# First projections of a two-layer backbone: block products in both layers, modulation blocks split between them, sums by POOL

## The chip, the cores and the metric

The kernel runs on one core of a Trainium2 chip, as one program. The metric is the device time of one execution in microseconds. PE is the matrix engine, DVE the vector engine, ACT the scalar engine, POOL the GpSimd engine, SP the engine that issues most of the DMAs. DVE and POOL names in the rows are followed by the kernel's line.

## What is computed

The reference is a backbone of two layers over 256 context tokens and 256 tokens (T = 512, D = 1024), in float32. Cut to what this change touches, one layer begins with

```python
mod_x = (s_c @ w_ada[l] + b_ada[l])[:, None, :]        # 6 D values from c
mod_c = s_cctx @ w_ada[l] + b_ada[l]                   # the same from c_ctx
hx = rms_norm(x, norm1_g[l]) * (1 + scx1) + shx1
hc = rms_norm(ctx, norm1_g[l]) * (1 + scc1) + shc1
px = hx @ w_in[l]
pc = hc @ w_in[l]
```

and goes on with three branches on the columns of px and pc (a recurrent scan, attention, an mLSTM), their merge, and a mixture of experts with 64 routed experts. The projection `h @ w_in` takes 40 tiles of 128 columns of its output here; the gate columns are computed elsewhere. The modulation has 12 blocks of 512 values for each layer, 24 in all: blocks 0 to 3 of a layer (shift and scale) are wanted for h ahead of that layer's projection, blocks 4 to 11 behind it.

## The kernel before

**Stages.** The program runs stage by stage: start (or, for layer 1, the combination of the first layer's experts), first projection, attention, mLSTM, the recurrent branch in three stages, merge, norm and routing, experts. A stage is a block in which each engine has its own instruction list; engines meet at semaphores, and at the end of a stage.

**First projection, layer 0** (`stage_projection`, L519). h lies in SBUF as 8 chunks of 128 rows by 512 tokens. w_in comes in 10 blocks of 2 MB into a ring of two. A block gives 4 tiles; for blocks 0 to 7 a tile is weights as stationary operand and h as moving one (features on the partitions), for blocks 8 and 9 the other way round (tokens on the partitions). Each tile is 8 matmuls of 128x512 accumulated in one of 6 PSUM banks (L599, L602); ACT copies it to its home (`pr`, `pn`, `vna`, `vml`; L628, L630) and so frees the bank. Beside this, the stage computes 20 modulation blocks: all but the first four of layer 0. SP loads one 2 MB block each into a ring of three. DVE sums it over its 8 chunks for both vectors: 2 multiplies (L657), then 14 multiply-adds (L659) of 128x512 from SBUF into `mod_acc`. PE sums over the partitions with 8 small matmul calls (`modulate`, L580), ACT copies the row out, PE transposes it (`turn`, L589), DVE adds the bias (L208, `finish`).

**First projection, layer 1** (`stage_projection_by_seven`). Two neighbouring tiles are one "pair": the product of a 2x2 block matrix (two column tiles by two halves of D) with a 2x2 block matrix (two halves of D by two halves of the tokens), done with seven block products instead of eight. Each product is 4 matmuls of 128x256 into one of 8 banks. Four of the operands are sums and differences of blocks: `right_sums` over h once (4 additions of 128x1024), `left_sums` for each pair (4 additions of 128x512), all on DVE. Products 1 and 2 take no sums; the order is p1, p2, p6, p7, p4, p5, p3. ACT copies p1 to SBUF, DVE adds the others up into the two tiles (L897 to L911, seven additions). Tiles that are wanted for the second half of the tokens alone ("late": 15 of them) stay single tiles of 8 matmuls over 256 columns, tile 15 a single tile over all 512 (L824). So a stage has 12 pairs and 16 single tiles. No modulation is computed here.

`units` is the list of pairs and single tiles in PE's order; in what follows unit numbers are not used, blocks are. The order of all engines' work is written out by hand, and each engine takes its instructions in that order.

Of the kernel before, what the change touches and what calls it, by code (L numbers as in the profile page):

```python
# [20 lines left out]
P = 128  # L21
D = 1024
KD = D // P
# [498 lines left out]
def stage_projection(nc, k, l, h, pr, pn, vna, vml):  # L522

    NBLK, NB = 10, 6
    ada = ADA_BLOCKS if l == 0 else []
    NA = len(ada)

    late = {R_T + c for c in range(KC)} | {GD_T} | {16 + t for t in (*range(NQ_T, NQ_T + 4), MQ_T, MQ_T + 1, *range(MO_T, MO_T + 4))}

    def first(n):  # L530
        return CTX if l == DEPTH - 1 and n in late else 0

    tile_done, tile_out, h_saved, ada0, ada1, ada2, zeroed, ada_summed, ada_done, ada_out, ada_turned, ada_mod = k.signals(
        "win_tile", "win_out", "h_saved", "ada_in0", "ada_in1", "ada_in2", "ada_zeroed",
        "ada_summed", "ada_block", "ada_row", "ada_turned", "ada_mod")
    win_in, ada_in, ring = k.win_in, (ada0, ada1, ada2), k.win_ring
    with ExitStack() as ctx:
        ps = ctx.enter_context(nc.psum_tensor(f"win_ps{l}", [P, NB, 512], F32))
        psA = ctx.enter_context(nc.psum_tensor(f"win_psA{l}", [P, 512], F32))
        psT = ctx.enter_context(nc.psum_tensor(f"win_psT{l}", [P, 512], F32))  # L540
        if NA:
            aring = ctx.enter_context(nc.sbuf_tensor("ada_ring2", [P, 3, KD, 512], F32))
            row = ctx.enter_context(nc.sbuf_tensor("mod_row2", [P, 2, P], F32))
            acc = ctx.enter_context(nc.sbuf_tensor("mod_acc", [P, 2, 2, 512], F32))
            pick = ctx.enter_context(nc.sbuf_tensor("mod_pick", [P, 3], F32))
        with nc.Block(no_gpsimd_drain=True) as block:

            @block.sync
            def _(sp):
                def load_ada(a):  # L550
# [6 lines left out]
                sp.dma_start(k.d_h, h[:]).then_inc(h_saved.sem, 16)  # L557
                load_ada(0)
                load_ada(1)
                for j in range(2, NBLK):  # L560
                    load_ada(2 * j - 2)
                    sp.wait_ge(tile_done.sem, tile_done.at(4 * (j - 1)))
                    load_projection(sp, k, l, j)
                    load_ada(2 * j - 1)
                for a in range(2 * NBLK - 2, NA):
                    load_ada(a)
                sp.wait_ge(h_saved.sem, h_saved.at(16))

            @block.tensor
            def _(pe):  # L570
                def modulate(a):
                    if a == 0:
                        pe.wait_ge(zeroed.sem, zeroed.at(1))
                    pe.wait_ge(ada_summed.sem, ada_summed.at(a + 1))
                    if a:

                        pe.wait_ge(ada_out.sem, ada_out.at(a))
                    for s in range(2):
                        for g in range(4):
                            last = pe.matmul(psA[32 * g:32 * g + 2, 0:P], pick[:, 1 - s:3 - s],  # L580
                                             acc[:, a % 2, s, g * P:(g + 1) * P], start=s == 0, stop=s == 1)
                    last.then_inc(ada_done.sem, 1)

                def turn(a):
                    pe.wait_ge(ada_out.sem, ada_out.at(a + 1))
                    if a:

                        pe.wait_ge(ada_mod.sem, ada_mod.at(a))
                    pe.transpose(psT[:, 0:P], row[:, a % 2], k.cst("ident")).then_inc(ada_turned.sem, 1)  # L589

                for j in range(NBLK):
                    pe.wait_ge(win_in[j % 2].sem, win_in[j % 2].at(j // 2 * 16 + 16))
                    for m in range(4):
                        n = 4 * j + m
                        if n >= NB:
                            pe.wait_ge(tile_out.sem, tile_out.at(n - NB + 1))
                        for c in range(KD):
                            if j < 8:
                                last = pe.matmul(ps[:, n % NB, first(n):T], ring[:, j % 2, c, m * P:(m + 1) * P],  # L599
                                                 h[:, c, first(n):T], start=c == 0, stop=c == KD - 1)  # L600
                            else:
                                last = pe.matmul(ps[:, n % NB], h[:, c, m * P:(m + 1) * P], ring[:, j % 2, c],  # L602
                                                 start=c == 0, stop=c == KD - 1)
                        last.then_inc(tile_done.sem, 1)
                        if NA and m % 2:
                            a = 2 * j + m // 2
                            if a > 1:
                                turn(a - 2)
                            if a:
                                modulate(a - 1)  # L610
                if NA:
                    turn(NA - 2)
                    modulate(NA - 1)
                    turn(NA - 1)

            @block.scalar
            def _(act):
                def row_out(a):
                    act.wait_ge(ada_done.sem, ada_done.at(a + 1))
                    if a >= 2:  # L620
                        act.wait_ge(ada_turned.sem, ada_turned.at(a - 1))
                    act.activation(row[:, a % 2], psA[:, 0:P], ACT.Copy).then_inc(ada_out.sem, 1)

                for n in range(4 * NBLK):
                    act.wait_ge(tile_done.sem, tile_done.at(n + 1))
                    if n < 36:
                        dst = (pr if n < 16 else pn if n < 32 else vna)[:, n % (16 if n < 32 else 4), first(n):T]
                        act.activation(dst, ps[:, n % NB, first(n):T], ACT.Copy).then_inc(tile_out.sem, 1)  # L628
                    else:
                        act.activation(vml[:, n % 4, :, 0:P], ps[:, n % NB].rearrange("p (h v) -> p h v", h=ML_HEADS),  # L630
                                       ACT.Copy).then_inc(tile_out.sem, 1)
# [86 lines left out]
def stage_projection_by_seven(nc, k, l, h, pr, pn, vna, vml):  # L718

    NBLK, NB = 10, 8
# [2840 lines left out]
```

## Time and profile before

| | us |
|---|---|
| runs, median of 3 | 2582.93 |
| runs, lowest and highest | 2571.88, 2588.47 |
| profiled execution, its own time | 2580.42 |
| profiled execution, span | 2578.6 |
| first projection, layer 0 (in the profile) | 43.1 to 339.1 |
| first projection, layer 1 (in the profile) | 1503.6 to 1711.1 |

The span reaches from the first to the last instruction of the profiled execution; its own time holds 1.8 us more, which lie around the span. All times of rows are microseconds from the start of the span. A matmul in float32 is recorded as two records, so 8 matmuls are x16. In a row of a timeline that covers several instructions, the second number is the time from the first one's start to the last one's end. Records of following matmuls overlap, so their cost is read from start to start.

### The profile page before, as it was taken

Reading aid. Unit: us, or ns where it says so; the run is one execution under the profiler, and the core shown is the slowest. Engines: PE = TensorE matmul, PEld = TensorE weight load, DVE = VectorE, ACT = ScalarE, POOL = GpSimd, SP = SyncE. Lnnn points to the kernel's source line nnn. Section 1 sums busy time; section 2 is a strip of 40 time slices with the busy share of each in tenths; the row PEclk is TensorE's granted clock in tenths of the full one; section 3 lists DMA queues with packets and bytes.
Section 4 is the critical chain, followed back from the end, with each engine's and each line's share of the span. In section 5 each row is a group of like instructions: output and inputs, shape, how many; then the busy total and the mean of one; then the engine's idle time right before and its main releaser. Section 6 shows DMA issues by size and latency. Waiting matters only on the chain. (4 is left out here: it accounts for less than half of the span.)

```text
span 2578.6 us, 46003 instructions
## 1 busy us (share of the span) xinstructions
PE 2268.9 (88%) x18482; PEld 1498.1 (58%) x18482; DVE 1163.6 (45%) x2585; ACT 691.8 (27%) x1554; POOL 393.3 (15%) x465
## 2 busy tenths in 40 slices
PE   6999989888889998899989689999888888888885
PEld 3444455548754444466656578877657876655453
DVE  3877765586642114542211563344676532531113
ACT  2111155454441002132222110025454431222220
POOL 0000000035610001132221000000134500222210
PEclk8999999989999998999999889999889998898997
DMA  9455401110025103799997733222210053899994
GB/s 381 196 209 236 175 34 43 64 60 4 4 106 205 73 0 127 282 405 396 375 354 279 320 124 123 99 74 94 95 40 4 4 191 116 339 415 380 383 378 165
DMA packets 80356, 474.20 MB, mean 184 GB/s; under 512 B 17296, under 2 KB 29200, under 8 KB 51728
## 3 DMA queue, kind: packets, MB, share of 16 engines
q1 hardware_dynamic: 55280, 419.82, 41.4%
q0 software_dynamic: 24864, 51.43, 5.3%
q8 instruction: 148, 2.42, 0.4%
q14 instruction: 64, 0.52, 0.1%
HBM read 439.99 MB, written 61.08 MB: 194 GB/s over the span
## 5 line engine op out<-in xcount | busy, mean ns | idle before, releaser
L2879 PE MATMUL xp_psG<-moe_ring,rt_xt 128*64 128x256 f32 (+1 forms) x2048 | 333.4, 411 | 44.7 <-DMA moe_ring<-in_moe 43.8
L2879 PEld LDWEIGHTS xp_psG<-moe_ring,rt_xt 128*64 128x64 f32 (+1 forms) x2048 | 230.2, 165 | 126.1 <-issue 61.4
L599 PE MATMUL win_ps<-h,win_ring 128*128 128x512 f32 x512 | 226.1, 600 | 5.4 <-PEq L292 5.4
L659 DVE SCALAR_TENSOR_TENSOR mod_acc<-ada_ring,cv_silu,mod_acc 128x512 f32<-128x512 f32 x280 | 197.9, 748 | 10.9 <-issue 0.4
L3136 DVE TENSOR_TENSOR rt_sg<-rt_sg,xp_psG 128x128 f32<-128x128 f32 x84 | 24.1, 287 | 360.7 <-ACT rt_sg L2953 360.7
L599 PEld LDWEIGHTS win_ps<-h,win_ring 128*128 128x128 f32 x512 | 97.0, 192 | 125.4 <-issue 125.4
L2900 PE MATMUL xp_psY<-moe_ring,rt_aT 128*64 128x512 f32 (+1 forms) x512 | 162.0, 602 | 1.6 <-DVE rt_aT L3143 1.6
L1274 POOL MEMSET ml_w<- 128x1536 f32 x4 | 5.4, 1376 | 765.0 <-POOLq L973 765.0
L2190 PE MATMUL sc_ps<-sc_NT,sc_XI 64*64 64x64 f32 x2560 | 108.4, 228 | 9.1 <-DVE sc_XI L2070 4.7
L2947 ACT ACTIVATE rt_xt<-xp_psT 128x512 f32<-128x512 f32 x168 | 91.0, 595 | 93.5 <-PE xp_psT L2864 93.4
L2185 PE MATMUL sc_ps<-sc_XI,sc_NT 64*64 64x64 f32 x2048 | 105.9, 226 | 8.5 <-issue 5.4
L2533 DVE TENSOR_TENSOR mg_gateb<-mg_gateb,mg_psY 128x512 f32<-128x512 f32 (+1 forms) x48 | 26.6, 555 | 190.7 <-PE mg_psY L2490 185.9
L2753 POOL DMA_INDIRECT y_rows<-rt_y,rt_dst x56 | 56.1, 1003 | 315.2 <-PE xp_psT L2864 194.9
L2070 DVE TENSOR_TENSOR sc_XI<-sc_ps,cst 128x256 f32<-128x256 f32 x160 | 67.7, 423 | 76.7 <-PE sc_ps L2190 75.3
L2953 ACT ACTIVATE rt_sg<-xp_psG 128x128 f32<-128x128 f32 x84 | 23.3, 277 | 292.9 <-PE xp_psG L2879 292.9
L2185 PEld LDWEIGHTS sc_ps<-sc_XI,sc_NT 64*64 64x64 f32 x2048 | 83.8, 135 | 19.9 <-issue 12.5
L2864 PEld LDWEIGHTS xp_psT<-cst,rt_xg 128*128 128x128 f32 x512 | 58.4, 143 | 61.3 <-issue 36.1
L2190 PEld LDWEIGHTS sc_ps<-sc_NT,sc_XI 64*64 64x64 f32 x2560 | 85.9, 134 | 11.3 <-DVE sc_XI L2070 6.2
L2900 PEld LDWEIGHTS xp_psY<-moe_ring,rt_aT 128*64 128x64 f32 (+1 forms) x512 | 51.7, 153 | 66.7 <-issue 60.7
L1929 ACT ACTIVATE sc_NT<-sc_ps 128x256 f32<-128x256 f32 x160 | 61.4, 384 | 106.1 <-PE sc_ps L2190 104.3
L2864 PE MATMUL xp_psT<-cst,rt_xg 128*128 128x128 f32 x512 | 70.5, 283 | 18.6 <-DMA rt_xg<-h_rows,rt_tok 18.6
L2504 PE MATMUL mg_psO<-mg_m,mg_wo 128*128 128x512 f32 (+1 forms) x256 | 83.0, 486 | 4.2 <-DVE mg_m L2537 4.2
(534 smaller groups left out, 4282.6 us busy)
## 6 DMA issues: line engine op xcount, KB each, us to landing
moe_ring<-in_moe SPq DMA_DIRECT2D x128, 1536.0 KB, 14.4
ada_ring<-in_ada SPq DMA_DIRECT2D x22, 2048.0 KB, 15.1
win_ring<-in_win SPq DMA_DIRECT2D x20, 2048.0 KB, 7.8
cb_yg<-y_rows SPq DMA_DIRECT2D x16, 1024.0 KB, 11.9
mg_ring<-in_mg SPq DMA_DIRECT2D x16, 768.0 KB, 4.7
mg_wo<-in_wo SPq DMA_DIRECT2D x2, 4096.0 KB, 13.8
pr<-y_rows SPq DMA_DIRECT2D x8, 1024.0 KB, 18.6
ml_gate_ring<-in_mg SPq DMA_DIRECT2D x12, 512.0 KB, 3.8
```

The source lines that it names most:

```text
L599: last = pe.matmul(ps[:, n % NB, first(n):T], ring[:, j % 2, c, m * P:(m + 1) * P], h[:, c, first(n):T], start=c == 0, stop=c == KD - 1)
L659: last = dve.scalar_tensor_tensor(out=acc[:, a % 2, s], in0=aring[:, a % 3, c], scalar=weight, in1=acc[:, a % 2, s], op0=ALU.mult, op1=ALU ...
L1929: act.activation(NT[d][:], psWT[d], ACT.Copy).then_inc(sem[d]["wtout"].sem, 1)
L2070: dve.tensor_tensor(XI[d][:], psW[d], level_mask(d, m), ALU.mult).then_inc(sem[d]["xi"].sem, 1)
L2185: pe.matmul(psW[d][to:to + HD, hp], wt, x, start=True, stop=True)
L2190: last = pe.matmul(out[to:to + HD], x, wt, start=True, stop=True)
L2504: last = pe.matmul(psO[:, m % 2, 0:N], wo[:, c, m * P:(m + 1) * P], mg[:, c, t0:T], start=c == 0, stop=c == KD - 1)
L2753: pool.indirect_dma_start(k.d_y[0:N * TOP_K], bass.IndirectOffsetOnAxis(ap=dst[:, column(u)], axis=0), y_rows[u % OUT], None, bounds_check ...
L2864: last = pe.transpose(psT[:, u % 2, c], xg[u % AHEAD][:, c * P:(c + 1) * P], k.cst("ident"))
L2879: last = pe.matmul(psG[at:at + m, u % 2, 0:2 * P].rearrange("p (q n) -> p q n", q=2), xt[:, u % 2, c, at:at + m], ring[:, slot, c:2 * KD:K ...
L2900: last = pe.matmul(psY[at:at + m, q], aT[:, u % 2, at:at + m], ring[:, slot, 2 * KD + 4 * q:2 * KD + 4 * q + 4], start=True, stop=True)
L2947: last = act.activation(xt[:, u % 2, q * 4:q * 4 + 4], psT[:, u % 2, q * 4:q * 4 + 4], ACT.Copy)
```

## The change

There is one `stage_projection` for both layers now, with 6 banks:

- Both layers use pairs. In layer 0 all 40 tiles go as 20 pairs, in layer 1 tiles 14 and 15 become a pair too (13 pairs, 14 single tiles).
- The modulation blocks are split: 12 (8 of layer 0, blocks 0 to 3 of layer 1) stay in layer 0's projection, 8 (blocks 4 to 11 of layer 1) go to layer 1's.
- DVE takes the chunk sums of the modulation in pieces (one chunk for both vectors) between the additions of a pair, in three portions; only pairs of blocks 0 to 7 carry pieces: 6 each in layer 0 (16 pairs), 8 each in layer 1 (8 of 9 pairs). PE's `modulate` for a block stands behind the unit that follows the one in which DVE ends its sums, `turn` one unit later.
- The modulation ring has two slots instead of three: the place of the token sums (`token`), and `vna` with a part of `vml`. Each block is loaded in two halves of 1 MB.
- `left_sums` of all pairs but the first two, and those over h for blocks 8 and 9, are made by POOL; `right_sums` and the first two stay with DVE.

The core of the diff:

```diff
-    ada = ADA_BLOCKS if l == 0 else []
+    HK = KD // 2
+    ada = [(i, b) for i, b in ADA_BLOCKS if (i == 0 or b < 4) == (l == 0)]
...
     late = {R_T + c for c in range(KC)} | {GD_T} | {16 + t for t in (*range(NQ_T, NQ_T + 4), MQ_T, MQ_T + 1, *range(MO_T, MO_T + 4))}
+    if l < DEPTH - 1:
+        late = set()
...
+    by_weights = [u for u, x in enumerate(units) if x[0] and x[1] < 8]
+    block_end = {x[1]: first_done[u] + (7 if x[0] else 1) for u, x in enumerate(units)}
+    last_unit = {x[1]: u for u, x in enumerate(units)}
+
+    per_unit = -(-NA * KD // len(by_weights))
+    summed_in = [by_weights[(KD * (a + 1) - 1) // per_unit] for a in range(NA)]
...
                 def load_ada(a):
-                    if a < NA:
-                        if a >= 3:
-                            sp.wait_ge(ada_summed.sem, ada_summed.at(a - 2))
-                        sp.dma_start(aring[:, a % 3], k.d_ada[ada[a][0], ada[a][1]].rearrange("p (k n) -> p k n", k=KD)
-                                     ).then_inc(ada_in[a % 3].sem, 16)
+                    if a >= 2:
+                        sp.wait_ge(ada_summed.sem, ada_summed.at(a - 1))
+                    src = k.d_ada[ada[a][0], ada[a][1]].rearrange("p (k n) -> p k n", k=KD)
+                    for i in range(2):
+                        sp.dma_start(halves[a % 2][i], src[:, i * HK:(i + 1) * HK]).then_inc(ada_in[a % 2].sem, 16)
...
+                def free(q):
+                    if q >= NB:
+                        pe.wait_ge(act_out.sem, act_out.at(copies[q - NB]))
+                        pe.wait_ge(dve_out.sem, dve_out.at(adds[q - NB]))
+
+                for u, (pair, j, m) in enumerate(units):
...
+                    for a in range(NA):
+                        if summed_in[a] == u - 2:
+                            turn(a)
+                    for a in range(NA):
+                        if summed_in[a] == u - 1:
+                            modulate(a)
...
+            @block.gpsimd
+            def _(pool):
+                pool.wait_ge(lefts.sem, lefts.at(2))
+                for i in range(2, len(by_weights)):
+                    u = by_weights[i]
+                    j, m = units[u][1:]
+                    pool.wait_ge(win_in[j % 2].sem, win_in[j % 2].at(j // 2 * 16 + 16))
+                    pool.wait_ge(done.sem, done.at(first_done[by_weights[i - 2]] + 7))
+                    left_sums(pool, left[:, i % 2], w_tile(j, m)).then_inc(lefts.sem, 1)
+                    if i == len(by_weights) - 1:
+                        pool.wait_ge(ada_summed.sem, ada_summed.at(NA - 1))
+                        for x in range(2):
+                            left_sums(pool, token[:, x], h_tile(2 * x)).then_inc(tokens.sem, 1)
...
                 right_sums(dve, right, h_part).then_inc(rights.sem, 1)
                 weight_sums(0)
                 weight_sums(1)
-                for i in range(2):
-                    left_sums(dve, token[:, i], h_tile(2 * i)).then_inc(tokens.sem, 1)
...
+                        pieces = [p * per_unit + i for i in range(per_unit)] if j < 8 else []
+                        a, b = len(pieces) // 3, 2 * len(pieces) // 3
...
+                        for i in pieces[:a]:
+                            accumulate(i)
...
+                        for i in pieces[a:b]:
+                            accumulate(i)
...
+                        for i in pieces[b:]:
+                            accumulate(i)
+                        if u == by_weights[-1]:
+                            feature_sums(8)
...
-                        (stage_projection_by_seven if l else stage_projection)(nc, k, l, h, pr, pn, vna, vml)
+                        stage_projection(nc, k, l, h, pr, pn, vna, vml)
```

How the instructions move. First PE in layer 1's projection, from the last pair of block 3 over block 4 (four half tiles) to the first products of block 5; before (L841 are pairs' products, L824 single tiles; ahead of these rows stand tile 14 and tile 15):

```order
L824 MATMUL win_ps<-h_1,win_ring 128x256 x8
L824 MATMUL win_ps<-h_1,win_ring 128x512 x8
L824 MATMUL win_ps<-h_1,win_ring 128x256 x32
L841 MATMUL win_ps<-h_1,win_ring 128x256 x8
L841 MATMUL win_ps<-win_right,win_left 128x256 x8
```

and with the change (L722 are pairs' products, L706 single tiles, L684 `modulate`, L693 `turn`):

```order
L722 MATMUL win_ps<-h_1,win_left 128x256 x4
L693 MATMUL win_psT<-cst,win_row 128x128
L684 MATMUL win_psA<-win_acc,win_pick 2x128 x8
L706 MATMUL win_ps<-h_1,win_ring 128x256 x8
L693 MATMUL win_psT<-cst,win_row 128x128
L684 MATMUL win_psA<-win_acc,win_pick 2x128 x8
L706 MATMUL win_ps<-h_1,win_ring 128x256 x8
L693 MATMUL win_psT<-cst,win_row 128x128
L706 MATMUL win_ps<-h_1,win_ring 128x256 x16
L722 MATMUL win_ps<-h_1,win_ring 128x256 x8
```

A modulation of block sums that DVE ends behind the last pair of block 3 now stands between the first and the second half tile of block 4. Then DVE in the same stage, from its first additions of the first pair to those of the second; before:

```order
L897 TENSOR_TENSOR pr<-win_ps,win_p 128x256
L899 TENSOR_TENSOR win_tmp<-win_ps,win_p 128x256
L901 MEMSET scratch 128x1
L902 TENSOR_TENSOR win_tmp<-win_ps,win_tmp 128x256
L904 TENSOR_TENSOR pr<-win_tmp,win_ps 128x256
L907 TENSOR_TENSOR win_tmp<-win_ps,win_tmp 128x256
L908 TENSOR_TENSOR pr<-win_ps,win_tmp 128x256
L911 TENSOR_TENSOR pr<-win_ps,win_tmp 128x256
L897 TENSOR_TENSOR pr<-win_ps,win_p 128x256
```

and with the change:

```order
L832 TENSOR_TENSOR pr<-win_ps,win_p 128x256
L791 TENSOR_SCALAR win_acc<-win_token,cv_silu 128x512 x2
L793 SCALAR_TENSOR_TENSOR win_acc<-win_token,cv_silu,win_acc 128x512 x2
L836 TENSOR_TENSOR win_tmp<-win_ps,win_p 128x256
L838 MEMSET scratch 128x1
L839 TENSOR_TENSOR win_tmp<-win_ps,win_tmp 128x256
L793 SCALAR_TENSOR_TENSOR win_acc<-win_token,cv_silu,win_acc 128x512 x6
L843 TENSOR_TENSOR pr<-win_tmp,win_ps 128x256
L846 TENSOR_TENSOR win_tmp<-win_ps,win_tmp 128x256
L847 TENSOR_TENSOR pr<-win_ps,win_tmp 128x256
L850 TENSOR_TENSOR pr<-win_ps,win_tmp 128x256
L793 SCALAR_TENSOR_TENSOR win_acc<-win_token,cv_silu,win_acc 128x512 x6
```

Two multiplies and 14 multiply-adds, one whole modulation block, have come between the seven additions of one pair.

## Rows read from the trace of the kernel before

**Rows 1.** The page, busy us (share of the span) and instructions of each engine

```profile
PE 2268.9 (88%) x18482; PEld 1498.1 (58%) x18482; DVE 1163.6 (45%) x2585; ACT 691.8 (27%) x1554; POOL 393.3 (15%) x465
```

**Rows 2.** Windows: us, busy us of engines, PE's granted clock, DMA share, GB/s

```profile
43.00:339.10 296.10, 294.40 (x980) 130.11 (x980) 222.79 (x395) 29.42 (x61) 0.00 (x0) 0.99 0.51 206
1503.60:1711.10 207.50, 206.71 (x928) 177.98 (x928) 76.41 (x153) 10.94 (x28) 0.00 (x0) 0.99 0.24 92
```

**Rows 3.** Who waited for whom, 40 to 345 us: total, times, longest

```profile
DVE mod L208 <- PE win_psT L589: 44.6, 19, 2.6
...
PE win_ps L599 <- PEq L292: 5.4, 1, 5.4
```

**Rows 4.** Timeline of PE, layer 0's projection: start, us, engine, line, what

```profile
102.82 14.00 PE L599 MATMUL win_ps<-h,win_ring 128*128 128x512 f32 x32
116.65 0.27 PE L589 MATMUL win_psT<-cst,mod_row 128*128 128x128 f32 x1
116.86 0.62 PE L580 MATMUL win_psA<-mod_acc,mod_pick 128*2 128x128 f32 x16
```

**Rows 5.** Timeline of PE, layer 1's projection: first pair, then the second

```profile
1520.03 3.62 PE L841 MATMUL win_ps<-h,win_ring 128*128 128x256 f32 x16
...
1532.12 3.19 PE L841 MATMUL win_ps<-h,win_ring 128*128 128x256 f32 x14
```

**Rows 6.** Timeline of DVE, one modulation block of layer 0's projection

```profile
102.38 0.23 DVE L208 TENSOR_TENSOR mod<-win_psT,par 128x4 f32<-128x4 f32 x2 [1.73 <-PE win_psT L589]
...
103.03 0.88 DVE L657 TENSOR_SCALAR mod_acc<-ada_ring,cv_silu 128x512 f32<-128x512 f32 x2 [0.26 <-PE win_psA L580]
103.98 10.34 DVE L659 SCALAR_TENSOR_TENSOR mod_acc<-ada_ring,cv_silu,mod_acc 128x512 f32<-128x512 f32 x14
```

**Rows 7.** Timeline of DVE, additions of a pair in layer 1's projection

```profile
1679.31 0.42 DVE L897 TENSOR_TENSOR vna<-win_ps,win_p 128x256 f32<-128x256 f32 x1
1679.64 0.41 DVE L899 TENSOR_TENSOR win_tmp<-win_ps,win_p 128x256 f32<-128x256 f32 x1
1680.18 0.06 DVE L901 MEMSET scratch<- 128x1 f32 x1
```

**Rows 8.** Timeline of DVE, start of layer 1's projection

```profile
1508.93 1.37 DVE L879 MEMSET pr<- 128x256 f32 x5
1510.22 0.63 DVE L693 TENSOR_TENSOR win_left<-win_ring 128x512 f32<-128x512 f32 x1
...
1512.89 0.68 DVE L693 TENSOR_TENSOR win_left<-win_ring 128x512 f32<-128x512 f32 x1
...
1523.76 0.42 DVE L897 TENSOR_TENSOR pr<-win_ps,win_p 128x256 f32<-128x256 f32 x1 [2.58 <-PE win_ps L841]
```

**Rows 9.** Timelines of DVE and POOL where both work, in other stages

```profile
994.87 0.69 DVE L470 TENSOR_TENSOR norm_tmp<-norm_tmp 128x512 f32<-128x512 f32 x1 [1.54 <-ACT norm_tmp L442]
...
996.44 1.06 POOL L462 TENSOR_TENSOR rt_wrs<-rt_wr,mod 128x512 f32<-128x512 f32 x1 [1.81 <-DMA rt_wr<-in_rt]
996.68 1.37 DVE L473 TENSOR_TENSOR norm_tmp<-norm_tmp 128x512 f32<-128x512 f32 x1
997.98 2.13 DVE L470 TENSOR_TENSOR norm_tmp<-norm_tmp 128x512 f32<-128x512 f32 x2
...
528.16 3.26 DVE L1709 TENSOR_TENSOR rf_sq<-kkn 128x512 f32<-128x512 f32 x4
...
598.43 0.41 DVE L2070 TENSOR_TENSOR sc_XI<-sc_ps,cst 128x256 f32<-128x256 f32 x1
```

**Rows 10.** Timeline of ACT, first instruction behind each of the two projections

```profile
339.10 2.19 ACT L993 ACTIVATE na_ksq<-pn 128x512 f32<-128x512 f32 x4 [1.17 <-PEq L546]
...
1711.14 2.19 ACT L993 ACTIVATE na_ksq<-pn 128x512 f32<-128x512 f32 x4 [10.76 <-PEq L801]
```

**Rows 11.** DMA issues in layer 0's projection: KB each, median us to landing

```profile
ada_ring<-in_ada SPq DMA_DIRECT2D x20, 2048.0 KB, 13.6
```

**Rows 12.** Window at the start of layer 0's projection, columns as in rows 2

```profile
43.00:47.90 4.90, 4.79 (x6) 2.19 (x7) 0.60 (x3) 0.00 (x0) 0.00 (x0) 0.51 0.93 374
```

More of the change, by code:

```diff
@@ L742, in stage_projection_by_seven @@
                 units.append((True, j, m))
-    NP = sum(u[0] for u in units)
-    first_of, pair_of, ends, bank = [], [], [], 0
+    pair_of, first_done, copies, adds = [], [], [], []
     for pair, j, m in units:
-        first_of.append(bank)
-        pair_of.append(sum(u[0] for u in units[:len(first_of) - 1]))
-        bank += 7 if pair else 1
-    copied, added = [], []
-    for pair, j, m in units:
+        before = units[:len(pair_of)]
+        pair_of.append(sum(u[0] for u in before))
+        first_done.append(sum(7 if u[0] else 1 for u in before))
         for name in PRODUCTS if pair else ("one",):
             by_act = name in ("one", "p1")
-            copied.append(by_act + (copied[-1] if copied else 0))
-            added.append((not by_act) + (added[-1] if added else 0))
+            copies.append(by_act + (copies[-1] if copies else 0))
+            adds.append((not by_act) + (adds[-1] if adds else 0))
+    NP = sum(u[0] for u in units)
+    by_weights = [u for u, x in enumerate(units) if x[0] and x[1] < 8]
[3 more added lines that the diff above has]
+    summed_in = [by_weights[(KD * (a + 1) - 1) // per_unit] for a in range(NA)]
     with ExitStack() as ctx:
@@ L797, in shaped @@
             return x.rearrange("p (h v) -> p h v", v=P) if n >= 36 else x
-        by_weights = [u for u, x in enumerate(units) if x[0] and x[1] < 8]
-        block_end = {units[u][1]: first_of[u] + (7 if units[u][0] else 1) for u in range(len(units))}
         with nc.Block(no_gpsimd_drain=True) as block:
@@ L812, in _, with modulate @@
             def _(pe):
+                def modulate(a):
+                    if a == 0:
+                        pe.wait_ge(zeroed.sem, zeroed.at(1))
+                    pe.wait_ge(ada_summed.sem, ada_summed.at(a + 1))
+                    if a:
+                        pe.wait_ge(ada_out.sem, ada_out.at(a))
+                    for s in range(2):
+                        for g in range(4):
+                            last = pe.matmul(psA[32 * g:32 * g + 2, 0:P], pick[:, 1 - s:3 - s],
+                                             acc[:, a % 2, s, g * P:(g + 1) * P], start=s == 0, stop=s == 1)
+                    last.then_inc(ada_done.sem, 1)
@@ L877, in _, with finish @@
+                def finish(a):
+                    ml, b = ada[a]
+                    dve.wait_ge(ada_turned.sem, ada_turned.at(a + 1))
+                    for s in range(2):
+                        finish_modulation(dve, k, ml, b, s, psT, psT[:, s:P:32])
+                    dve.drain()
+                    if b in (2, 3, 8, 9):
+                        scale_modulation(dve, k, ml, b)
+                    dve.memset(k.scratch[:, 0:1], 0.0).then_inc(ada_mod.sem, 1)
                 right_sums(dve, right, h_part).then_inc(rights.sem, 1)
-                for n in (*range(R_T, R_T + KC), GD_T):
-                    dve.memset(pr[:, n, 0:CTX], 0.0)
@@ L922, in stage_projection_by_seven @@
+        for sg, n in zip((*win_in, done, act_out, dve_out, taken, lefts, tokens, rights, h_saved, *ada_in, zeroed, ada_summed, ada_done,
+                          ada_out, ada_turned, ada_mod),
+                         (80, 80, len(copies), copies[-1], adds[-1], NP, len(by_weights), 2, 3, 16, 16 * NA, 16 * NA, 1, NA, NA, NA, NA, NA)):
             sg.advance(n)
```

361 lines of the change are left out of this document (132 added, 229 removed).

## Prediction

> **What bounds the kernel now.** I read the summary first, then the two projections as stretches, then who waited for whom in them, then single rows. The summary shows PE busy for 2268.9 us of 2578.6 and DVE for 1163.6 [rows 1]; that is an average. A unit is a pair of tiles or a single tile. I call the first projection of layer 0 stage A (43.1 to 339.1 us, 296.0 us) and that of layer 1 stage B (1503.6 to 1711.1 us, 207.5 us) [rows 2, 10]. In both, PE is busy over 99% of the time, DVE 75% in A and 37% in B [rows 2]. The waits say the same: in A DVE stood still for 44.6 us in all until PE had turned a modulation row, and PE itself waited for nothing after its start [rows 3]. So both stages are bound by PE, and A has some 70 us of DVE time to spare, B 130 us. The question is whether what the change hands to DVE still fits beside what is left on PE.
>
> **Prices from the trace.** A matmul over 128x512 is two records; 32 records take 13.8 us from the end of a modulation (102.82) to the next turn (116.65), so a plain tile (8 matmuls) costs 6.9 us [rows 4]. A pair with seven products (28 matmuls over 128x256) runs from 1520.03 to 1532.12: 12.1 us, a product 1.73 us, a half tile 3.45 us [rows 5]. A turn with a modulation costs PE the time from 116.65 to the end of its last record, 0.8 us, of which the modulation is 0.6 [rows 4].
> On DVE a modulation block is 2 multiplies and 14 multiply-adds: 103.03 to 103.98 + 10.34, so 11.3 us; one eighth ("a piece") 1.48 us, the first 0.95. Its finish takes 0.65 us (102.38 to 103.03) [rows 6]. The seven additions that put a pair together, read where they stand close: p2 to p6 0.33, p6 with drain and memset 0.60 [rows 7]; for the other five I take 0.33 to 0.4 each and 0.1 for each of two drains behind them, 2.1: 3.07 us. Sums over h take 5.3 us (stage start 1503.60 to 1508.93), sums over a weight pair 2.7 us (1510.22 to 1512.89) [rows 8].
> POOL's part stands nowhere in these stages. The nearest rows are in the norm stage, same tile size: POOL took 1.06 us for a 128x512 product with two SBUF inputs. Beside it a DVE addition with two SBUF inputs took 1.37 us, where alone it takes 0.69, and the next pair of them 2.13 instead of 1.3. So two POOL operations cost DVE some 1.4 us, 0.7 each [rows 9]. A sum group is four of them. About three quarters of DVE's time in a unit are multiply-adds from SBUF, so I take 3 of 4 as colliding: x = 3 x 0.7 = 2.1 us a unit. Bounds: 0 (all fall beside additions out of PSUM, or POOL waits and DVE doesn't), and 4 x 1.06 = 4.2 (each holds DVE for its whole length). POOL's own lateness costs nothing: a group starts when the pair two before has left PE and is wanted over 15 us later.
> The rule that speaks against this change stands in the Trainium skill, "SBUF — State Buffer", section "Who interferes with whom": a DVE instruction with two SBUF inputs and a GpSimd instruction that reads SBUF use one port, and the second blocks fully until the first is through. By that rule the trace agrees (996.68 + 1.37 is 0.55 behind the end of the POOL operation at 997.50); by the rule at its worst the sum is that of rival 3.
>
> **Stage A, part by part.** PE: 40 tiles become 20 pairs, 40 x 6.9 = 276 against 20 x 12.1 = 242, and 8 of 20 modulations go. 16 pairs by weights carry 12 modulations: 12.1 + 0.75 x 0.8 = 12.7 us a unit. DVE in such a unit: 3.07 + 12 x 11.3 / 16 = 8.5 + finish 0.5 = 12.0 us, plus x = 14.1 us. DVE's is the longer, and with six banks for seven products PE can't run ahead of it, so DVE sets the pace. The sum:
> start 5.3 + 2 x 2.7 + memsets 0.8 = 11.5 us before DVE takes its first product (PE waits behind its second product for the first sums; in A nothing covers this, in B block 0 does);
> 16 units x 14.1 = 225.6;
> sums over weight block 8, 4.9, for which PE waits in front of the third product of pair 17; then 5 products 8.6, three pairs 36.2, last turns and modulation 1.4 and the tail 0.9: together 52.0.
> 289.1 us instead of 296.0: -6.9. At x = 0 PE sets the pace: 11.5 + 16 x 12.7 + 52.0 = 266.7, -29.3.
> DMAs: three slots become two, but each block's load is issued a whole block of DVE work ahead (16 us and more), where a load landed 13.6 us after its issue in the median beside others [rows 11]. I cost them at 0; without that cover some 2 us for each of four blocks. On SP's queue a weight block's load, which waits for PE, now stands ahead of some modulation loads, but PE is done with a block before DVE is. ACT copies one product of a pair where it copied two tiles, and was busy for 29.4 of 296 us [rows 2]: nothing. POOL's two token sums wait until the last modulation block but one is through; they are wanted a unit and a half later: nothing.
>
> **Stage B.** It stays equal up to DVE's first product at 1523.8, since the first sums lie beside block 0 [rows 5, 8]. Then eight pairs of nine carry one whole modulation block each: DVE needs 3.07 + 11.3 = 14.4 us, plus x = 16.5, PE 12.1 + 0.8 = 12.9. Here PE's order matters. Each modulation waits until DVE is through its whole block. That for the block of the sixth pair (the last of block 3) stands behind the first half tile of block 4, so three half tiles queue behind it; that for the eighth (the last of block 5) stands behind the first half tile of block 6, and the rest of the stage queues there. So PE can't use these tiles to catch up with DVE. The path is: 8 x 16.45 = 131.6 of DVE; three finishes 1.95; modulation 0.6, three half tiles 10.35, turn 0.3 and two products 3.45, 14.7 together; then modulation 0.6, half tile 3.45, turn 0.3, pair 12.1, block 7 13.8, four pairs 48.4 and the tail 1.0, 79.7. Sum 227.9 us from 1523.8, instead of 187.3: +40.6. At x = 0 +23.8. That tiles 14 and 15 now go as a pair (12.1 for 3.45 + 6.9) is 1.7 of it at most, hidden under DVE. Two banks less (six for eight) cost nothing of their own while DVE sets the pace: PE then stands in front of a bank instead of in front of a modulation.
> PE stands for 7 to 12 us at these two places. After an idle time of 5.4 us [rows 3] it ran at a granted clock of 0.51, so 1.2 instead of 2.4 GHz, for the first 4.9 us of A [rows 12], which costs 2.4 us: two such restarts, +5.
> Moving the sums off DVE saves DVE 2.7 us a group in B, but where they stood in B it cost PE nothing.
>
> **Sum.** The profiled execution took 2580.4 us (span 2578.6, 1.8 around it), 2.5 under the median of the runs shown. 2580.4 - 6.9 + 40.6 + 5 = 2619.1. In x: 2568.7 + 24x above x = 0.7.
>
> **Rivals.**
> 1. POOL's sums cost DVE next to nothing (x near 0). For it: an addition out of PSUM (L2070) at 598.43 took its usual 0.41 beside POOL. Against it: the two-input rows [rows 9]. A -29.3, B +23.8, restarts +5: 2579.9. Chance 0.20.
> 2. Not slower: B's modulations hide in DVE's 130 us of idle time as A's did, PE pays only its own share, 1.7 + 8 x 0.8 = 8.1, and A gets the whole gain: 2580.4 - 29.3 + 8.1 = 2559.2. For it: 76 + 90 us of DVE work are less than B's 207 us. Against it: the work is tied to eight units, not spread over B. Chance 0.08.
> 3. Each POOL sum holds DVE for its full 1.06 us, x = 4.2: A +26.7, B +57.4, restarts 5: 2669.5. It decides as soon as DVE's multiply-adds and POOL's operations alternate strictly. For it: the DVE addition of 996.68 met a running POOL operation and ended at 998.05, 0.55 behind it, so had waited it out [rows 9]. Against it: four two-input additions of 128x512 at 528.16 took 3.26 us beside POOL all through, 0.5 more than 4 x 0.69 [rows 9]. Chance 0.17.
> The forecast has 0.55.
>
> **How the numbers follow.** 1% (25.8 us) is about what a measurement of this kernel tells from no change. Against the median 2582.9 slower by over 1% begins at 2608.8, which is x = 1.7: that is rival 3 and three quarters of the forecast's share, 0.58. Within 1%: rival 1, most of rival 2, the rest of the forecast, 0.37. Faster by over 1% needs 2557, which no case gives with its own middle: 0.05. The range takes in rival 1 and x up to 3.4: 2577 to 2650.
>
> **What would show it.** Right: in A DVE busy over 90% up to pair 16, PE with waits at bank changes; units 14 us apart; in B units 16 to 17 us apart over the six pairs, and PE idle ahead of two modulations for 7 us or more, on DVE; multiply-adds beside POOL over 1 us instead of 0.75. Wrong: units of 12.7 us in A (no collision), or B's end under 1730 us, or DVE waiting for blocks from DMA.

## The result, and the profile after

The changed kernel takes 2624.1 us (median; 2618.5 to 2626.9 in 4 runs), the kernel before beside it 2581.3 us. The ratio is 1.0174, 95% interval 1.0153 to 1.0195: slower by 1.7%. The profiled execution of after took 2618.5 us, its span is 2616.7.

The page of after begins with the busy time of each engine (for before, [rows 1]):

```profile
PE 2247.4 (86%) x18986; PEld 1596.5 (61%) x18986; DVE 1291.0 (49%) x2744; ACT 674.8 (26%) x1533; POOL 538.8 (21%) x565
```

PE has 21.5 us less to do than before, DVE 127.4 more. The two stages as windows (PE, PEld, DVE, ACT, POOL busy, granted clock, DMA share, GB/s), A first:

```profile
41.40:342.10 300.70, 263.15 (x1324) 220.44 (x1324) 254.31 (x419) 11.00 (x32) 92.84 (x64) 0.97 0.39 147
1505.70:1760.95 255.25, 222.83 (x1088) 189.28 (x1088) 170.34 (x288) 12.57 (x36) 51.91 (x36) 0.93 0.37 140
```

Against [rows 2, 10] stage A went from 296.0 to 300.7 us and stage B from 207.5 to 255.3. PE, which was busy over 99% of both, now stands idle for 37.6 us of A and 32.4 us of B. Who it waited for, in the waits of stage A and then of stage B (sum, times, longest):

```profile
PE win_ps L722 <- DVE pn L843: 11.1, 6, 2.2
PE win_ps L722 <- DVE pr L843: 10.8, 7, 2.1
...
PE win_ps L722 <- DVE win_right L542: 9.5, 1, 9.5
```

```profile
PE win_psA L684 <- DVE win_acc L793: 13.1, 1, 13.1
```

In A it waits 13 times, 1.7 us in the mean, for a bank that DVE has not emptied (L843 is the fourth addition), which is DVE setting the pace. In B the waits are few and long. PE's timeline there shows both places that the prediction names:

```profile
1625.41 0.44 PE L693 MATMUL win_psT<-cst,win_row 128*128 128x128 f32 x1 [9.47 <-DVE scratch L808]
1625.79 1.03 PE L684 MATMUL win_psA<-win_acc,win_pick 128*2 128x128 f32 x16
1626.75 4.62 PE L706 MATMUL win_ps<-h,win_ring 128*128 128x256 f32 x16
...
1679.97 1.03 PE L684 MATMUL win_psA<-win_acc,win_pick 128*2 128x128 f32 x16 [13.09 <-DVE win_acc L793]
1680.93 4.84 PE L706 MATMUL win_ps<-h,win_ring 128*128 128x256 f32 x16
```

After each, the modulation takes 1.03 us where it takes 0.62 elsewhere, and the first half tile 4.6 to 4.8 us where it takes 3.6: the restarts. The granted clock is 0.74 over 1625.79 to 1631.30 and 0.72 over 1679.97 to 1685.80.

The fixed points of the two stages stand in DVE's and ACT's timelines: stage A's first pair, the sums over weight block 8, B's first pair, the first finish after the sixth pair, and the first pair behind block 4; then the first instruction behind each stage ([rows 8, 10] before):

```profile
52.54 0.40 DVE L832 TENSOR_TENSOR pr<-win_ps,win_p 128x256 f32<-128x256 f32 x1
...
287.93 1.22 DVE L537 TENSOR_TENSOR win_right<-win_ring 128x1024 f32<-128x1024 f32 x1
...
1525.03 0.42 DVE L832 TENSOR_TENSOR pr<-win_ps,win_p 128x256 f32<-128x256 f32 x1 [6.74 <-PE win_ps L722]
...
1624.89 0.22 DVE L208 TENSOR_TENSOR mod<-win_psT,par 128x4 f32<-128x4 f32 x2
...
1641.95 0.42 DVE L832 TENSOR_TENSOR pn<-win_ps,win_p 128x256 f32<-128x256 f32 x1 [9.09 <-PE win_ps L722]
```

```profile
342.11 1.15 ACT L935 ACTIVATE na_ksq<-pn 128x512 f32<-128x512 f32 x2 [10.76 <-PEq L650]
...
1760.95 1.15 ACT L935 ACTIVATE na_ksq<-pn 128x512 f32<-128x512 f32 x2 [10.76 <-PEq L650]
```

Stage A is 11.1 us to the first pair, 235.4 us for 16 units (14.7 each), 54.2 us behind them. Stage B is 19.3 us to the first pair, 99.9 us for six pairs and their finishes, 17.0 us to the pair of block 5, 38.0 us for that and the next to the modulation at 1679.97, and 81.0 us to the end.

What POOL does to DVE is now to be seen directly. DVE's modulation blocks, two of its additions out of PSUM between them (L843, L846), and then the operations of POOL that stand at the same times in POOL's timeline:

```profile
57.24 4.76 DVE L793 SCALAR_TENSOR_TENSOR win_acc<-win_token,cv_silu,win_acc 128x512 f32<-128x512 f32 x4
...
62.08 0.42 DVE L843 TENSOR_TENSOR pr<-win_tmp,win_ps 128x256 f32<-128x256 f32 x1
62.41 0.42 DVE L846 TENSOR_TENSOR win_tmp<-win_ps,win_tmp 128x256 f32<-128x256 f32 x1
...
63.60 3.64 DVE L793 SCALAR_TENSOR_TENSOR win_acc<-win_token,cv_silu,win_acc 128x512 f32<-128x512 f32 x4
...
67.72 2.89 DVE L793 SCALAR_TENSOR_TENSOR win_acc<-win_token,cv_silu,win_acc 128x512 f32<-128x512 f32 x4
...
71.59 1.90 DVE L791 TENSOR_SCALAR win_acc<-vna,cv_silu 128x512 f32<-128x512 f32 x2
73.57 3.26 DVE L793 SCALAR_TENSOR_TENSOR win_acc<-vna,cv_silu,win_acc 128x512 f32<-128x512 f32 x2
```

```profile
58.26 1.53 POOL L527 TENSOR_TENSOR win_left<-win_ring 128x512 f32<-128x512 f32 x1 [57.79 <-PE win_ps L722]
59.75 1.70 POOL L528 TENSOR_TENSOR win_left<-win_ring 128x512 f32<-128x512 f32 x1
61.60 1.53 POOL L530 TENSOR_TENSOR win_left<-win_left,win_ring 128x512 f32<-128x512 f32 x1
63.27 1.27 POOL L532 TENSOR_TENSOR win_left<-win_ring,win_left 128x512 f32<-128x512 f32 x1
70.30 1.44 POOL L527 TENSOR_TENSOR win_left<-win_ring 128x512 f32<-128x512 f32 x1 [5.76 <-PE win_ps L722]
```

Four multiply-adds take 2.89 us when POOL is idle (67.72). The first group of POOL, 58.26 to 64.54, makes the two fours beside it 4.76 and 3.64: 2.6 us lost. The next makes the two multiplies 1.90 where they took 0.88 [rows 6] and two multiply-adds 3.26, some 1.4 alone by 67.72: 2.9 us lost. The two additions out of PSUM take their usual 0.42 us although POOL adds beside them; so do the 33 of stage A that run beside POOL.

### The profile page after: what moved, and what is told of

The parts are those of the page before. It is cut to its first block and busy times, and to the rows that moved or that the text cites. A ratio compares the mean times of both kernels' runs of the same rounds, so it can differ in the third digit from the quotient of the medians.

```text
span 2616.7 us, 47585 instructions
## 1 busy us (share of the span) xinstructions
PE 2247.4 (86%) x18986; PEld 1596.5 (61%) x18986; DVE 1291.0 (49%) x2744; ACT 674.8 (26%) x1533; POOL 538.8 (21%) x565
## 5 line engine op out<-in xcount | busy, mean ns | idle before, releaser
L722 PE MATMUL win_ps<-win_right,win_left 128*128 128x256 f32 x600 | 145.9, 390 | 31.6 <-DVE pr L843 18.1
L722 PEld LDWEIGHTS win_ps<-win_right,win_left 128*128 128x128 f32 x600 | 115.3, 195 | 53.5 <-issue 35.1
L793 DVE SCALAR_TENSOR_TENSOR win_acc<-win_token,cv_silu,win_acc 128x512 f32<-128x512 f32 x140 | 123.0, 919 | 4.2
L722 PE MATMUL win_ps<-h,win_ring 128*128 128x256 f32 x400 | 93.9, 388 | 7.1 <-PEq L292 5.4
L527 POOL TENSOR_TENSOR win_left<-win_ring 128x512 f32<-128x512 f32 x21 | 28.5, 1357 | 339.3 <-PE win_ps L722 303.9
L2132 PEld LDWEIGHTS sc_ps<-sc_NT,sc_XI 64*64 64x64 f32 x2560 | 85.7, 133 | 14.5 <-issue 7.2
L722 PEld LDWEIGHTS win_ps<-h,win_ring 128*128 128x128 f32 x400 | 75.6, 193 | 20.8 <-issue 10.7
```

Source lines behind the costliest of these rows:

```text
L527: eng.tensor_tensor(out[:, 0], a(1, 0), a(1, 1), ALU.add)
L722: last = pe.matmul(ps[:, (q + f) % NB, 0:256], x[:, c], y[:, c], start=c == 0, stop=c == HK - 1)
L793: last = dve.scalar_tensor_tensor(out=acc[:, a % 2, s], in0=ada_part(a, c), scalar=weight, in1=acc[:, a % 2, s], op0=ALU.mult, op1=ALU.add)
L2132: last = pe.matmul(out[to:to + HD], x, wt, start=True, stop=True)
```

## The experiments

All times are medians beside runs of the kernel before on the same chip. Because the stages between A and B and behind B vary by some us from one execution to the next, the lengths of the two stages are the first reading. Each is read from one profiled execution; where the same stage was profiled more than once it came out within 1 us (A before 296.0 and 295.1, A as changed 300.7 and 301.3, B as spread 224.3 and 224.6).

**Do POOL's sums cost DVE anything, and what of them does?** Four versions of who makes the left sums.

POOL makes no sums; its waits and releases stay, and the sums of all pairs but the first two, and the token sums, are left out:

```
-   left_sums(pool, left[:, i % 2], w_tile(j, m)).then_inc(lefts.sem, 1)
+   pool.drain()
+   pool.memset(k.scratch[:, 4:5], 0.0).then_inc(lefts.sem, 1)
```

> The changed kernel with POOL's sums left out (14 weight groups and 2 token groups in stage A, 7 and 2 in stage B; a one-element memset releases the waiters, so products p3, p5, p6, p7 use stale operands). Theory (POOL's operations hold up DVE's two-input operations): the pairs of stage A come every 12.7 instead of 14.7 us, stage A takes 268 to 272 us instead of 300.7, stage B 232 to 238 instead of 255.3, the time falls from 2624 to 2572 to 2582. Rival (the pairs are long because PE and DVE hand over through six banks, whatever POOL does): pairs stay at 14.7, the time within 5 us of 2624.

Its windows of A and B:

```profile
41.30:304.70 263.40, 256.29 (x1324) 219.24 (x1324) 206.03 (x420) 11.05 (x33) 1.60 (x16) 0.99 0.44 168
1809.60:2043.10 233.50, 219.31 (x1088) 187.54 (x1088) 145.08 (x288) 12.61 (x36) 1.19 (x9) 0.96 0.41 153
```

A took 263.4 us, 37 less than in the changed kernel and 5 below the range expected; B took 233.5, as expected. The time was 2898.9 us, far outside the expectation: between A and B 1505 us passed in place of 1164. The numbers that reach those stages are others here; that their length hangs on them is inferred, and was not tried. So this run tells of the two stages and not of the time.

POOL writes what it would have summed into (eight memsets, two of each quarter) and reads nothing; the sums are replaced by zeros:

```
+def write_only(eng, out):
+    for f in range(4):
+        eng.memset(out[:, f], 0.0)
+        eng.drain()
+        last = eng.memset(out[:, f], 0.0)
+    return last
```

> The changed kernel with POOL's four additions of a group replaced by eight memsets of the same tiles, about the same time on POOL, which read nothing (the sums are left out, zeros stand in their place). Theory, with reads as the cause: as without POOL's sums, 12.7 us a pair in stage A, 2572 to 2582. Rival (any work of POOL on these tiles holds up DVE): pairs at 14.7, 2615 to 2630.

```profile
43.40:308.10 264.70, 258.69 (x1324) 220.96 (x1324) 207.91 (x419) 11.00 (x32) 65.52 (x128) 0.98 0.44 167
1473.70:1709.30 235.60, 221.05 (x1088) 188.76 (x1088) 145.54 (x288) 12.57 (x35) 36.41 (x72) 0.95 0.40 152
```

POOL is busy for 65.5 us in A (the sums took it 92.8, so it is not quite the same time), and A takes 264.7 us, 1.3 more than with no POOL work at all; B 235.6. The time is 2566.2 us, 6 below the range expected, ratio 0.9944 (0.9924 to 0.9965). So it isn't POOL's being at work that makes the pairs long. The memsets differ from the sums in that they read nothing, and 66 multiply-adds that ran beside them took their usual 0.75 us. One thing the memsets do hold up, a little: 8 of the 24 multiplies ran beside them and took 0.73 us in the mean for 0.48, and these 2 us are the whole difference in DVE's busy time (207.9 for 206.0).

POOL makes each sum group twice, nothing else changed:

```
+   left_sums(pool, left[:, i % 2], w_tile(j, m))
+   pool.drain()
    left_sums(pool, left[:, i % 2], w_tile(j, m)).then_inc(lefts.sem, 1)
```

> POOL makes every group of sums twice, nothing is left out. Theory: the collision cost x of 2.7 us a unit doubles where DVE is busy beside it, pairs in stage A at 16.7 to 17.4 us, stage A 333 to 344, stage B 270 to 277, the time 2670 to 2690. Rival (POOL's sums cost only if they come late): a group then takes 12 us and is still early, so the time stays within 8 us of 2624.

```profile
42.90:388.20 345.30, 282.74 (x1324) 233.21 (x1324) 298.15 (x419) 11.02 (x32) 188.55 (x128) 0.90 0.34 128
1555.20:1834.80 279.60, 226.94 (x1088) 192.04 (x1088) 192.78 (x289) 12.63 (x36) 106.23 (x72) 0.89 0.34 128
```

A 345.3, B 279.6 us; 2698.6 us, ratio 1.0456 (1.0426 to 1.0486). All three lie above their ranges, by 1.3, 2.6 and 8.6 us; the rival was off by far more. DVE's busy time in A gives the price: 207.9 us with memsets, 254.3 with 64 additions by POOL, 298.2 with 128. That is 46.4 / 64 = 0.73 us and 90.2 / 128 = 0.70 us for each. It is linear. This is a mean over all additions of POOL, those that meet nothing included. Taken one by one, 57 of the 64 in the changed kernel's stage A stand for 0.3 us or more beside a multiply-add or multiply that is held up. Held up are 46 multiply-adds, by 39.5 us together, and 9 multiplies, by 9.3: 3.6 meetings a unit, 0.86 us each.

All left sums on DVE, POOL idle, each group where its buffer comes free:

```
-   @block.gpsimd
-   ...
+   for i in range(2, len(by_weights)):
+       if p == ready(i):
+           weight_sums(i)
```

> All sums back on DVE (nothing left out), one group behind the additions of the pair before or two before. DVE pays 2.7 us a group by itself and no collision. Theory: 12.0 + 2.7 = 14.7 us a pair, the same as with POOL, so stage A within 4 us of 300.7 (plus 5 where the token sums fall before the last pairs), the time within 10 us of 2624. Rival (POOL takes the sums off DVE at less than they cost there): over 2640.

```profile
42.10:339.80 297.70, 265.72 (x1324) 218.10 (x1324) 246.89 (x483) 11.02 (x32) 0.00 (x0) 0.97 0.40 149
1500.50:1752.40 251.90, 220.25 (x1088) 186.53 (x1088) 168.43 (x324) 12.59 (x35) 0.00 (x0) 0.95 0.38 142
```

2622.3 us, ratio 1.0166 (1.0142 to 1.0191): the same as with POOL, with A 3.0 and B 3.4 us shorter. In A the 16 groups cost DVE 39.0 us (246.9 - 207.9), where on POOL they cost it 46.4. Handing them to POOL saved nothing.

**Is it the modulation blocks that lengthen stage B, or the two banks less and POOL's sums?** Stage B without its eight modulation blocks (left at zero; neither loaded, summed nor turned), its POOL sums and six banks as changed:

```
-    ada = [(i, b) for i, b in ADA_BLOCKS if (i == 0 or b < 4) == (l == 0)]
+    ada = [(i, b) for i, b in ADA_BLOCKS if i == 0 or b < 4] if l == 0 else []
```

> Stage B here runs without its eight modulation blocks (neither summed, turned nor loaded; what they would give is left at zero); stage A and all else stay as changed, POOL's sums, six banks and the pair of tiles 14 and 15 in stage B too. Theory (stage B is longer because each modulation block ties 11 us of DVE to one pair): stage B falls from 255.3 us to 208 to 212, pairs 12.1 to 12.5 us apart, and PE nowhere waits over 2 us for a modulation; the time is 2576 to 2582 us if what follows stage B takes what it took. Rival (two banks less, or POOL's sums, hold stage B by themselves): it stays above 225 us.

```profile
1504.50:1713.50 209.00, 208.18 (x952) 182.56 (x952) 59.50 (x133) 10.35 (x27) 45.07 (x36) 0.99 0.24 91
```

B took 209.0 us with PE busy over 99%, and as before no wait for DVE. So of the 47.8 us that B lost, 46.3 (255.3 - 209.0) hang on the modulation blocks. It does not follow that POOL's sums cost nothing beside the blocks: with memsets for the sums B took 235.6 us, 19.7 less. The time (2808.1 us) says nothing, since what follows B, which took 1089 us in place of 856, computes with other numbers here. Here POOL's 36 additions, beside little work of DVE, take 45.07 / 36 = 1.25 us each; beside DVE's blocks in stage A 92.84 / 64 = 1.45.

**Is it their amount or where they stand?** The 64 pieces of B spread over pairs (5 or 4) and single tiles (2 or 3), and the sums over weight block 8 behind unit 20:

```
-    per_unit = -(-NA * KD // len(by_weights))
+    share = {2: 2, 3: 2, 4: 5, 5: 4, 6: 5, 7: 4, 8: 5, 9: 4, 10: 3, 11: 2, 12: 3, 13: 2, 14: 5, 15: 4, 16: 2, 17: 2, 18: 5, 19: 3, 20: 2}
```

> Stage A as changed. In stage B the same eight modulation blocks, but their 64 pieces (one eighth of a block each) spread over pairs (4 or 5 each) and single tiles (2 or 3 each) in place of eight whole blocks on eight pairs. Theory (what costs is that the work is tied to eight units and PE's order waits on it, not the amount of DVE work): pairs 11 to 13 us apart, no wait of PE over 3 us, stage B 215 to 225 us in place of 255.3, the time 2585 to 2595 us. Rival (DVE's work and its collisions with POOL cost the same wherever they stand): stage B stays at 245 us or more.

The window of B, and PE's longest waits for DVE in it:

```profile
1508.90:1733.20 224.30, 216.89 (x1088) 185.75 (x1088) 173.77 (x288) 12.57 (x35) 54.52 (x36) 0.98 0.43 160
```

```profile
PE win_psA L731 <- DVE win_acc L840: 4.9, 1, 4.9
...
PE win_ps L769 <- DVE pn L890: 1.7, 1, 1.7
```

B took 224.3 us, 31 less than as changed, with DVE busy 3.4 us longer. So 31 of the 46.3 us hang on placement and not on the amount of work; 15 are left, in which PE's own share of the eight modulations lies (8 x 0.8 us by the prediction's price). The sums over weight block 8 moved in the same edit, so their part is not told apart. Two details missed: pairs were up to 14.5 us apart, and one wait was 4.9 us. The time was 2594.5 us, ratio 1.0072 (1.0049 to 1.0095).

**Is stage A paced by the pieces?** B as spread; in A three of the twelve blocks are taken whole by PE and DVE sums nine, 5 or 4 pieces a unit:

```
+        kinds, pe_at = 'DPDPDDPDDDDD', (3, 5, 8)
+            share[u] = (5, 4)[x % 2]
+    for c in range(KD):
+        for g in range(4):
+            last = pe.matmul(psA[32 * g:32 * g + 2, 0:P], k.silu[:, c], by_pe_slot[:, c, g * P:(g + 1) * P],
+                             start=c == 0, stop=c == KD - 1)
```

> Stage B as in the spread version. In stage A nine of the twelve modulation blocks on DVE (5 or 4 pieces a unit in place of 6) and three taken whole by PE (the activation as the stationary side, the block as the moving one, 32 products of 128x128); the left sums stay on POOL. Theory (stage A is paced by DVE and so by its pieces): a unit takes 3.07 + 4.5 x 1.41 + 0.4 + collisions of 2.7 = 12.5 us, about the 12.1 to 12.7 us of PE, stage A 268 to 276 us, PE's three blocks costing about 2 us each; the time 2562 to 2578 us. Rival (a fixed cost of the units or of the products in two halves, not the number of pieces, holds stage A): it stays above 290 us and the time above 2580.

```profile
41.60:319.20 277.60, 261.48 (x1468) 223.90 (x1468) 220.34 (x371) 11.02 (x32) 94.53 (x64) 0.97 0.42 160
```

```profile
PE win_ps L769 <- POOL win_token L532: 13.4, 1, 13.4
```

A went from 301 to 277.6 us, 1.6 us outside the range expected. The waits say why: PE stood 13.4 us for POOL's token sums. They lie in the slot of the even blocks, and with nine blocks on DVE the last one is even, so POOL began only when all was summed. The time was 2574.2 us, ratio 0.9983 (0.9971 to 0.9994).

The same with all left sums on DVE:

> As the hybrid version, with all left sums on DVE and nothing on POOL. If POOL's sums hold DVE by about what they save it (2.7 us a group), stages A and B and the time come out within 6 us of the version with the sums on POOL. Rival (with fewer pieces beside them POOL's sums are hidden, or the other way round the collisions are worth more than 2.7 us): stage A differs by 10 us or more between the two.

```profile
42.90:316.90 274.00, 261.85 (x1468) 224.21 (x1468) 215.36 (x435) 11.02 (x32) 0.00 (x0) 0.97 0.42 162
1482.20:1716.30 234.10, 220.53 (x1088) 188.30 (x1088) 168.25 (x324) 12.60 (x35) 0.00 (x0) 0.95 0.41 153
```

A within 4 us, as expected, but B 9.6 us longer than with POOL, and the time 2586.9 us (ratio 1.0017, 0.9999 to 1.0036), 12.7 above; both miss the 6 us expected. In the two profiles A and B together account for 6 us of it, and the stages outside them were 9.3 us longer, for which no run gives a cause. DVE was busy 6 us less in that B and PE still waited 12.7 us for modulations, in two waits, where with POOL it was one of 4.9. So equal prices do not make the two the same once PE's margin is thin: where a group stands in DVE's order counts too. That is read from the waits, not shown by an experiment of its own.

**Both ends mended.** The two slots change places for an odd number of blocks, and one of B's eight blocks goes to PE, so DVE has 56 pieces there:

```
+        if len(of_dve) % 2:
+            halves = halves[::-1]
-        kinds, pe_at = "D" * NA, ()
+        kinds, pe_at = "DPDDDDDD", (6,)
```

> The hybrid version with the sums on POOL, and two edits. The two slots for modulation blocks change places where DVE takes an odd number of blocks, so that POOL's two token sums wait for the last block but one and not for the last (PE stood 13.4 us for them in stage A of the hybrid version); and one of stage B's eight modulation blocks is taken whole by PE, which leaves DVE 56 pieces in place of 64. Theory (both stages are then bound by PE almost throughout, and what is left over before is the modulation itself): stage A 277.6 - 10 to 13 = 265 to 268 us, stage B 224.5 - 4 to 7 = 218 to 221 us, the time 2556 to 2563 us, ratio to before 0.991 to 0.994. Rival (what is taken from one wait comes back at the next bank or modulation): stage A stays above 273 us and the time above 2568.

```profile
43.20:315.20 272.00, 261.15 (x1468) 223.66 (x1468) 222.67 (x371) 11.02 (x32) 92.60 (x64) 0.98 0.42 163
1480.20:1696.70 216.50, 215.60 (x1136) 185.55 (x1136) 163.57 (x272) 12.60 (x35) 53.33 (x36) 0.99 0.44 166
```

```profile
PE win_ps L771 <- DVE win_right L542: 7.5, 1, 7.5
```

2560.5 us, ratio 0.9924 (0.9908 to 0.9940): better than both kernels, and than every version here that computes all of the reference. B came out 1.5 us under its range. The time lies in its range. A came out between theory and rival: of the 13.4 us taken from POOL's token sums, 7.5 came back as a wait for DVE's sums over weight block 8, which stand next.

**How much do the other stages vary?** The kernel before, profiled again:

> The kernel before, profiled a second time, to see how much everything outside stages A and B varies between two executions: it took 2075.0 us in the first profile of before and 2060.7 in that of the changed kernel. If that difference is variation between executions, this profile has the rest anywhere from 2060 to 2080 us with stages A and B within 1 us of 296.0 and 207.5; if the change itself shortens what follows, the rest is within 3 us of 2075.

A was 295.1 us, B 207.0 and the rest 2076.1, against 2075.0 in its first profile. In the changed kernel it was 2060.7, in the six other versions that compute all of the reference 2066.8 (spread B), 2069.0 (all sums on DVE), 2070.5 (hybrid), 2071.6 (the best), 2071.9 (sums twice) and 2079.9 (hybrid, sums on DVE). The two profiles of before agree, yet the versions are spread over 19 us to both sides of them, so this run does not tell variation from a gain. One thing that differs is the granted clock: over 80 to 240 us behind B's end it is 0.90 and 0.89 in the two profiles of before and 0.95 in those of after and of the best version.

```profile
1791.10:1951.10 160.00, 136.18 (x1391) 103.11 (x1394) 102.93 (x228) 77.43 (x180) 39.68 (x42) 0.90 0.19 62
```

```profile
1841.00:2001.00 160.00, 135.39 (x1538) 102.30 (x1538) 107.42 (x237) 80.13 (x186) 42.37 (x46) 0.95 0.19 62
```

The first is before, the second after. 0.05 of 160 us is 8 us at most. But the clock does not order the others: the version with sums twice has 0.90 there and the same rest (2071.9) as the best one with 0.95 (2071.6). So why the rest differs stays open, and so does why the clock stays up longer there.

## Why the prediction came out as it did

The time forecast was 2619; measured were 2624.1 in the median and 2618.5 in the profiled execution, to which the sum was made. That this agrees to a us is partly luck: two errors offset each other.

- **Stage A, the pace.** Right in kind: DVE was busy for 221.8 of the 235.4 us of the 16 units (94%), and PE waited at banks. The term that was mis-sized is x, what POOL's sums cost DVE in a unit: 2.7 us by the pace (14.7 - 12.0, where 12.0 is the prediction's own figure for DVE without them) and 2.9 by DVE's busy time, for 2.1. The step that failed is "I take 3 of 4 as colliding: x = 3 x 0.7", and both factors were low: 3.6 of 4 meet an instruction that is held up, and such a meeting costs 0.86 us. The 0.70 to 0.73 measured is a mean over all additions, so it is not the same quantity as the 0.7 taken for one collision. The multiply-adds alone cost 2.5 us a unit (39.5 / 16); the multiplies with one SBUF input, which the prediction did not count, 0.6 more (71.59). Over sixteen units: +9.8 us. The additions out of PSUM were rightly left out: none was held up.
- **Stage A, the rest.** The start was 11.1 for 11.5. Behind the units stood 54.2 for 52.0 us: PE's 9.5 us wait for the sums over block 8 was forecast, the slow restart behind it was not; its first 16 records took 5.86 us where those of a half tile take 3.6. Both restarts in the sum were put in B. Together A was 11.6 us longer than forecast, and so not 6.9 shorter but 4.7 longer than before.
- **Stage B, the pairs.** Six pairs and their finishes were 99.9 us for 100.65. The higher x does not show here because POOL made only 19 additions beside them and not 24: it then waited 35.5 us for a weight block.
- **Stage B, the two places.** Both are where they were said to be, with waits of 9.5 and 13.1 us (7 to 12 forecast, so the second was longer). From the first to the next pair 17.0 us, 14.7 and a restart of 2.4 forecast; from the last modulation to the end 81.0, 79.7 and 2.4. The two pairs between took 38.0 for 32.9: a weight group of POOL falls beside the first and both token groups beside the second, so 12 additions in place of the 8 x 3/4 counted. At 0.7 each that is 8.4 us for 4.2, most of the 5.1; the remaining 0.9 is not accounted for. That POOL's token sums cost "nothing" was right for PE's waiting for them and wrong for DVE. B as a whole was 255.3 us, 2.1 above the 253.2 that the sum gives with its restarts. That placement costs 31 us was shown by the spread version, that banks and POOL without blocks cost 1.5 us by the one without blocks (209.0 for 207.5), and that POOL's reads beside the blocks cost 19.7 us by the one with memsets (235.6). The parts overlap (31 + 19.7 is more than 46.3): a shorter block on DVE is also one that PE waits less for.
- **The rest of the kernel** was taken as unchanged and was 14.3 us shorter in this profile. With A (+11.6) and B (+2.1) that gives back the forecast time. No step of the prediction stands behind this part; that is the luck.
- **Rival 1** (x near 0) names the right ends for what POOL's reads cost: without them 264.7 for its 266.7 us in A, and 235.6 in B for 207.5 + 23.8 + 5 = 236.3. But the reads do collide. **Rival 2** fell with the order of B as written; spread, B hides 31 of the 47.8 us and keeps 16.8, where the rival says 8.1. **Rival 3** fell: A would have needed 322.7 us. Both rows weighed for and against it tell less than was read from them: the addition of 996.68 ended 0.55 us behind POOL's operation and takes 0.69 alone, so it had not waited all of it out; and POOL's operations beside 528.16 were TENSOR_SCALARs, not additions of two inputs. The blocking rule of the Trainium skill, "SBUF — State Buffer", section "Who interferes with whom", is borne out in kind (multiply-adds with two SBUF inputs are held up by POOL's additions and not by its memsets), but 0.70 to 0.73 us was lost for each addition of POOL, not its whole 1.25 us and more.

## What to carry to other kernels

Work handed to an idle engine is free only if it doesn't hold up the engine that sets the pace: here four additions on POOL cost DVE 2.9 us, by their reads, and the same four on DVE itself 2.4. Slack counted over a stage is worth nothing where the order ties the work to single units and the next engine waits for the end of each; count it between two waits. And when a wait goes, look at what stands next to it: of the 13.4 us gained in front of the token sums more than half was handed to the sums behind them.

## What the hardware did that was not expected

- DVE's multiplication by a scalar with one SBUF input of 128x512 (0.44 us alone, [rows 6]) is held up by POOL's additions too, the longest in stage A for 1.59 us: a pair of them took 1.90 us, and 2.78 us in B while POOL's additions ran beside it:

```profile
1659.43 2.78 DVE L791 TENSOR_SCALAR win_acc<-vna,cv_silu 128x512 f32<-128x512 f32 x2
```

- POOL loses too: its 128x512 addition takes 1.25 us beside little of DVE's work and 1.45 beside DVE's blocks, and 1.06 in [rows 9] is another operation and no measure for it.
- POOL's memsets of the same buffers leave DVE's multiply-adds alone (0.75 us beside them) but hold up these multiplies (up to 0.82 us for 0.48). So for the multiplies POOL's reads are not needed. In all the memsets cost DVE 1.9 us (206.0 us busy without, 207.9 with 65.5 us of them).
- Additions with one input in PSUM were not held up by POOL at all (0.42 us beside it, 62.08 and 62.41 above).
